# Half-height position keys in latent attention, and the gate multiplication one pass later

## What was changed

Three things. The keys' position part `KP` was two tiles of 128 partitions, each with the keys in one half and zeros in the other, so that a matmul over all 128 partitions picks the right head of the pair; it becomes one tile with the keys in both halves, without zeros, and the matmul takes only the 64 partitions of its head. Two memsets go. And in VectorE's loop the gate multiplication stands in pass 8 instead of pass 7.

```diff
--- before.py
+++ after.py
@@ -1558,7 +1558,7 @@
         row_ffn, _t = carve(_t, D)
         QP, _t = carve(16384, 4, SEQ)
         W_A2, _t = carve(17408, 512)
-        KP, _t = carve(17408, 2, SEQ)
+        KP, _t = carve(17920, SEQ)
         kpart = ffn_g[:, 0, :]
         part = scr[:, 0, :].rearrange("p (a b) -> p a b", a=4)
         junk, _t = carve(0, NT, D)
@@ -1686,10 +1686,11 @@
                 else:
                     pe.wait_ge(MX.roped, 1)
                     pe.wait_ge(MX.up_copied, 8)
+                half = slice(h % 2 * 64, h % 2 * 64 + 64)
                 for q, keys, cols in ((slice(0, P), slice(0, P), slice(0, P)),
                                       (slice(P, SEQ), slice(0, SEQ), slice(P, 384))):
                     pe.matmul(ps[4][:, cols], QN[:, h, q], KN[:, h, keys], start=True, stop=False)
-                    mm = pe.matmul(ps[4][:, cols], QP[:, h // 2, q], KP[:, h % 2, keys], start=False, stop=True)
+                    mm = pe.matmul(ps[4][:, cols], QP[half, h // 2, q], KP[half, keys], start=False, stop=True)
                 mm.then_inc(AT.scores, 1)
 
             def values(h):
@@ -1949,14 +1950,12 @@
             dve.tensor_tensor(GK, GK, LX, ALU.mult).then_inc(MX.kdec, 1)
             dve.wait_ge(IN.rope, 1)
             dve.wait_ge(IN.sin, 2)
-            dve.memset(KP[64:P, 0], 0.0)
-            dve.memset(KP[0:64, 1], 0.0)
-            dve.tensor_tensor(KP[64:P, 1], XB[64:P], cosT[64:P], ALU.mult)
+            dve.tensor_tensor(KP[64:P], XB[64:P], cosT[64:P], ALU.mult)
             for a, b in ((64, 96), (96, 64)):
                 ins = dve.tensor_tensor(kpart[a:a + 32], XB[b:b + 32], sinT[b:b + 32], ALU.mult)
             dve_link(ins)
-            dve_link(dve.tensor_tensor(KP[64:P, 1], KP[64:P, 1], kpart[64:P], ALU.subtract))
-            dve.tensor_copy(KP[0:64, 0], KP[64:P, 1]).then_inc(MX.keys_turned, 1)
+            dve_link(dve.tensor_tensor(KP[64:P], KP[64:P], kpart[64:P], ALU.subtract))
+            dve.tensor_copy(KP[0:64], KP[64:P]).then_inc(MX.keys_turned, 1)
             n = 0
             for bank, name, ks, slot in ((4, "q_norm", (0, 1), 8), (5, "q_norm", (2,), 10), (6, "kv2_norm", (0, 1), 11)):
                 n += len(ks)
@@ -2072,7 +2071,7 @@
                                   ALU.subtract).then_inc(AT.lo, 1)
 
             for n in range(11):
-                if n == 7:
+                if n == 8:
                     dve.wait_ge(MX.sigmoid, 1)
                     for i, (t, h, cols) in enumerate(HALVES):
                         if i < 3:
```

## What the kernel has to compute

```python
q = (rms_norm(c_q, q_norm) @ w_uq).reshape(B, S, MLA_HEADS, MLA_NOPE + MLA_ROPE)   # 8 x (128 + 64)
q_nope, q_pe = q[..., :MLA_NOPE], apply_rope(q[..., MLA_NOPE:], ...)
k_pe = apply_rope(k_pe, cos, sin)                                                 # one for all heads
s = (jnp.einsum('bqhd,bkhd->bhqk', qn_b, k_nope)
     + jnp.einsum('bqhr,bkr->bhqk', qp_b, k_pe)).astype(jnp.float32) * scale
...
p = jax.nn.softmax(s, axis=-1)
y_a = gla_branch(...) @ w_o_gla
y_b = mla_branch(...) @ w_o_mla
g_a, g_b = jnp.split(jax.nn.sigmoid(h @ w_gate + b_gate), 2, axis=-1)
mixed = (g_a * y_a + g_b * y_b) @ w_out
```

## The kernel as it stood

| | |
|---|---|
| time, median of 3 runs | 1283.02 us (1277.37 to 1284.11) |
| profiled execution: its own time, its span | 1283.02 us, 1281.2 us |
| mean granted TensorE clock | 0.987 |
| busy: TensorE, weight loads, VectorE, ScalarE, GpSimd | 94%, 85%, 56%, 55%, 69% |
| chain that ended last | TensorE 81%, VectorE 8%, ScalarE 3% |
| head loop (`scores` at L1691) | first start 986.0 us, last 1022.0 us |
| TensorE busy in 1000 to 1010, 1010 to 1020, 1020 to 1024.2 | 10.00, 10.00, 4.20 us |
| the two memsets at L1952 and L1953 | 0.27 us each, at 885.32 and 885.68 us |
| TensorE's wait at L1359 (near 543 us), granted clock of 540 to 545 and 545 to 550 | 4.2 us; 0.76 and 0.56 |

### Profiler output for the unedited kernel

One profiled execution on the slowest core, in us unless ns is written; L12 is line 12 of the kernel. 1 busy time (PEld: TensorE's weight loads), 2 busy tenths in 40 slices (PEclk: granted clock), 3 DMA queues, 4 the chain that ended last, 5 costly groups with the idle time before them and its releaser, 6 DMA issues.

```text
span 1281.2 us, 23414 instructions
## 1 busy us (share of the span) xinstructions
PE 1201.9 (94%) x8140; PEld 1084.9 (85%) x8140; DVE 721.3 (56%) x1483; ACT 705.4 (55%) x1317; POOL 883.3 (69%) x372
## 2 busy tenths in 40 slices
PE   5888899997899999799999999899999999999997
PEld 3887799876899999688899999788789887999996
DVE  4557736636466666854566666449335634434444
ACT  4766557655355555565565555665456445544442
POOL 3854733346598888543688888688778556888882
PEclk9999999999999999999999999999999999999999
DMA  6668622224766666422466666466557335666650
GB/s 228 188 147 152 195 83 84 76 76 147 224 183 195 191 187 199 145 83 66 148 184 194 191 188 194 139 208 183 164 163 218 128 114 150 179 186 187 185 165 33
DMA packets 61063, 203.46 MB, mean 159 GB/s; under 512 B 6320, under 2 KB 12592, under 8 KB 60864
## 3 DMA queue, kind: packets, MB, share of 16 engines
q1 hardware_dynamic: 53280, 192.96, 49.4%
q10 hardware_dynamic: 7712, 9.52, 3.7%
HBM read 198.26 MB, written 4.19 MB: 158 GB/s over the span
## 4 chain that ended last, share of the span: by engine, by line
PE 81%; DVE 8%; ACT 3%; issue 3%; POOL 1%; ACTq 1%; DVEq 0%; POOLq 0%
PE bank L180 19%; PE bank L181 18%; PE bank L182 18%; PE solve L182 5%; PE solve L181 5%; PE solve L180 5%; DVE xlo L324 1%; ACTq L1333 1%; POOL wlo L167 1%; PE bank L838 0%; ACT whi L163 0%; ACT xhi L318 0%; DVE area L733 0%; PE bank L1691 0%; DVE root_tmp L1247 0%
## 5 line engine op out<-in xcount | busy, mean ns | idle before, releaser
L167 POOL TENSOR_TENSOR wlo<-raw,whi 128x1024 fp32r<-128x1024 f32 x364 | 878.1, 2436 | 375.4 <-ACT whi L163 373.9
L163 ACT ACTIVATE whi<-raw 128x1024 fp32r<-128x1024 f32 x364 | 381.4, 1055 | 147.2 <-PE bank L182 131.5
L180 PE MATMUL bank<-xhi,whi 128*128 128x256 f32 x928 | 271.7, 293 | 14.0 <-DVE xlo L324 8.6
L181 PE MATMUL bank<-xlo,whi 128*128 128x256 f32 x928 | 265.8, 286 | 0.0
L182 PE MATMUL bank<-xhi,wlo 128*128 128x256 f32 x928 | 265.6, 286 | 0.0
L180 PEld LDWEIGHTS bank<-xhi,whi 128*128 128x128 f32 x928 | 181.1, 195 | 20.1 <-DVE xlo L324 10.0
L180 PE MATMUL bank<-whi,xhi 128*128 128x512 f32 (+2 forms) x456 | 178.4, 391 | 7.1 <-issue 4.0
L181 PEld LDWEIGHTS bank<-xlo,whi 128*128 128x128 f32 x928 | 181.2, 195 | 1.1
L182 PEld LDWEIGHTS bank<-xhi,wlo 128*128 128x128 f32 x928 | 181.1, 195 | 0.0
L182 PE MATMUL bank<-whi,xlo 128*128 128x512 f32 (+2 forms) x456 | 174.2, 382 | 0.0
L181 PE MATMUL bank<-wlo,xhi 128*128 128x512 f32 (+2 forms) x456 | 174.1, 382 | 0.0
(11 more groups left out here) (416 smaller groups left out, 1735.1 us busy)
## 6 DMA issues: line engine op xcount, KB each, us to landing
raw<-in_stream SPq DMA_DIRECT2D x364, 512.0 KB, 3.6
band_scratch<-band ACTq DMA_DIRECT2D x1, 3072.0 KB, 35.1
area<-band_scratch ACTq DMA_DIRECT2D x2, 1024.0 KB, 11.8
resid<-in_x SPq DMA_DIRECT2D x2, 512.0 KB, 5.4
scr<-in_row_b_gate ACTq DMA_DIRECT2D x1, 1024.0 KB, 4.6
out<-resid SPq DMA_DIRECT2D x4, 256.0 KB, 2.0
tab<-in_tabs ACTq DMA_DIRECT2D x1, 640.0 KB, 6.9
area<-in_row_final ACTq DMA_DIRECT2D x1, 512.0 KB, 5.6
```

What stands on the lines that cost most here:

```text
L163: act.activation(whi[:, n.s, :], raw[:, n.s, :], ACT.Copy).then_inc(hi_ready, 1)
L167: pool.tensor_tensor(wlo[:, n.s, :], raw[:, n.s, :], whi[:, n.s, :].bitcast(F32), ALU.subtract).then_inc(lo_ready, 1)
L180: nc.tensor.matmul(out_ap, a_hi, b_hi, start=start, stop=False)
L181: nc.tensor.matmul(out_ap, a_hi, b_lo, start=False, stop=False)
```

## Timing with the edit

The edit cost 1.1% of the run time.

| | before | changed |
|---|---|---|
| time, median of 4 runs each | 1282.44 us (1277.37 to 1284.11) | 1295.12 us (1294.34 to 1297.34) |
| ratio | | 1.0108, 95% interval 1.0078 to 1.0140 |
| profiled execution: its own time, its span | 1283.02, 1281.2 us | 1294.97, 1293.1 us |
| mean granted TensorE clock | 0.987 | 0.983 |

The kernel became 12.7 us slower by the medians; 7.2 us had been predicted. Nearly all of the difference of the two spans, 11.9 us, arises between the first score matmul (986.25 us before, 986.77 after) and the clock-keeping matmuls at L290 behind the output projections (1073.10 before, 1084.99 after): 86.85 us became 98.22, that is +11.4 us. The remaining 0.5 us had come up ahead of the stage. Behind it nothing differs: from L290 to the end both take 208.1 us.

The account below looks back on a forecast made before the run. TensorE was taken as the bound: 5.2 us of hole plus 2 us of clock gave +7.2 us against 1283.0, less about half a microsecond, 1289.7 us. Smaller-loss cases were 1285.7 and 1288.2 us; no upper end was given.

Parts of the forecast that it names:

- the wait before step 8: Head loop, ninth step: TensorE's first matmul waits for the four moved gate multiplications, starting at 1029.6 instead of 1024.25, 5.3 us.
- these don't move: Pass with the moved gate multiplications: head 7's exponentials stay in place, so the split can't begin before 1026.68 us.
- the clock: TensorE behind the new hole: the granted clock probably falls, 2 us added, 1.7 to 3.4 us with a chance of about 0.75.
- two earlier waits: TensorE idle 2.7 us near 826 and 4.2 us near 543; clock losses behind them 1.7 and 3.4 us.
- The position matmuls ... keep their columns; I expect no saving: Position matmuls in the head loop: 64 rows contracted instead of 128, same columns, so no saving was expected.
- half the time for half the rows: Position matmuls: in the strongest case against a 0.5% slowdown, 64 rows take half the time, saving 2.6 us over eight heads.
- two matmuls side by side: Position matmuls in the head loop: ruled out, since their neighbours use all rows and nothing can run beside them.
- a small wait that vanished: A later wait of 0.1 us, expected to go away once the hole is there.
- the two memsets: VectorE at 885 us: two memsets of 0.27 us each are removed while TensorE doesn't wait; the gain was called small.
- two times for smaller losses: Whole kernel: 1285.7 us if the clock holds and 64 rows take half the time, 1288.2 us if the clock alone holds.
- the half microsecond that is taken off: Whole time: about half a microsecond subtracted because the median lies near the upper end of its three runs.

## Afterwards

### Why the prediction was wrong

**The main cause of the measured slowdown.** Two costs of like size add up. Moving the gate multiplication one pass later makes TensorE wait for VectorE and then run at half clock: alone, it lengthened the stage from the first scores to the end of the output projections by 6.65 us. Contracting the position part over 64 rows amid matmuls over 128 makes TensorE pause at each change of height (the number of rows contracted): alone, it lengthened the same stage by 5.1 us. Both together lengthened it by 11.4 us, from 86.85 to 98.22; between the medians of the whole times (1282.44 and 1295.12 us) lie 12.7 us.

**Right in size, one premise by luck: the wait before step 8.** Step 8 is the first in which TensorE writes again the banks that the gate multiplications read. The prediction followed its first matmul back to the four multiplications, placed them behind that pass's split (the subtraction that gives `xlo`), and got a hole of 5.3 us. With the gate multiplication moved alone it was 5.27 us.

The split hangs on the exponentials of head 7, and the prediction said without a reason that these don't move. They could have moved. Before, the multiplications stood ahead of head 7's row maximum, which began at 1024.11 us, 1.08 us after its scores were done; moved, they let it begin 0.04 us after. But the last small instruction of the maximum (128 x 2 numbers) ended in both kernels when GpSimd's subtraction ended, and became 1.0 us longer. Timelines of GpSimd and VectorE, before:

```profile
1022.95 2.38 POOL L167 TENSOR_TENSOR wlo<-raw,whi 128x1024 fp32r<-128x1024 f32 x1 [2.92 <-ACT whi L163]
1024.11 0.28 DVE L2053 CUSTOM_DVE_ANT_0 area<-bank,tab 128x128 f32<-128x128 f32 x1
...
1024.78 0.58 DVE L2056 TENSOR_SCALAR att_stat<-att_stat 128x2 f32<-128x2 f32 x1
```

With the gate multiplication moved alone:

```profile
1026.43 2.35 POOL L167 TENSOR_TENSOR wlo<-raw,whi 128x1024 fp32r<-128x1024 f32 x1 [2.92 <-ACT whi L163]
1026.55 0.29 DVE L2053 CUSTOM_DVE_ANT_0 area<-bank,tab 128x128 f32<-128x128 f32 x1 [1.26 <-PE bank L1692]
...
1027.23 1.58 DVE L2056 TENSOR_SCALAR att_stat<-att_stat 128x2 f32<-128x2 f32 x1
```

In the changed kernel:

```profile
1028.30 2.36 POOL L167 TENSOR_TENSOR wlo<-raw,whi 128x1024 fp32r<-128x1024 f32 x1 [3.71 <-ACT whi L163]
```

GpSimd ends at 1025.33, 1028.78 and 1030.66 us; VectorE's small instruction at 1025.36, 1028.81 and (1029.68 + 1.01) 1030.69. So the exponentials stayed where they were against TensorE's step, for a reason that the prediction didn't have: with 0.58 us for the small instruction in both, the hole would have been about 4.3 us, an estimate from these rows.

In the changed kernel the hole was 4.50 us, since its two parts interact. With longer score blocks GpSimd is further along when the maximum comes, so the small instruction took 1.01 us instead of 1.58, and the chain behind it was 0.6 us shorter. The other 0.2 us are TensorE's own: from the end of the scores to its idleness it was busy for 1.40 us instead of 1.22. That VectorE and GpSimd get in each other's way is read from these coinciding ends, and no run separated the two engines.

**Right in kind, somewhat too large: the clock.** The prediction took 2 us for it, from 1.7 and 3.4 us behind two earlier waits, summed over windows of the granted clock. Behind the hole the granted clock stood at 0.50, the 1.2 GHz level, for about 3 us of TensorE's work; with the hole filled by matmuls that nobody reads it stayed at 1.00 and the next step took 2.86 us instead of 4.30. The price was 1.4 us. Summed over windows as the prediction did, it is 1.7 us (2 us at 0.64, 2 us at 0.50); the sum also counts about 0.3 us of idleness in which the clock had already fallen. The Trainium skill, "TensorE: Matmul & The Clock Gate", section "Why this matters for your kernels", advises against idle gaps between bursts of matmuls, since the clock then falls to half; the trace agrees, 0.50 after 4.5 us of idleness.

**Wrong: "The position matmuls ... keep their columns; I expect no saving", taken as no cost.** This is the step that failed. The 64-row matmuls did indeed save nothing. The prediction looked for a gain (half the time for half the rows, or two matmuls side by side), found none, and put down zero; a loss wasn't asked for. Measured, a full step of TensorE's loop over the heads went from 5.31 to 6.07 us, +0.76, with four changes between 128 and 64 rows per head. With the same matmuls ordered so that the height changes twice per head the step was 5.69 us, +0.38; with that order and all matmuls at 128 rows, 5.31. So the cost is 0.19 us per change, and not per matmul. It is alike both ways: into 64 rows the distance from one start to the next grew from 0.43 to 0.63 us, out of them from 0.22 to 0.41 and from 0.44 to 0.63.

The views of the weight loads (PEld) show how. Before:

```profile
1001.00 0.41 PEld L1692 LDWEIGHTS bank<-area 128*128 128x128 f32 x2
...
1001.21 0.59 PE L1692 MATMUL bank<-area 128*128 128x256 f32 x2
```

Changed:

```profile
1004.00 0.18 PEld L1693 LDWEIGHTS bank<-area 64*128 64x128 f32 x1 [0.33 <-issue]
1004.00 0.48 PE L1693 MATMUL bank<-area 64*128 64x256 f32 x1
...
1004.62 0.19 PEld L1701 LDWEIGHTS solve<-area 128*128 128x128 f32 x1 [0.33 <-issue]
```

At equal height the weights load 0.21 us ahead of their matmul, while the one before still streams. At a change the load begins only with its own matmul's row: at 1002.95, 1003.37, 1004.00 and 1004.62 us in this head, the last two times after 0.33 us of idleness. It no longer runs ahead, in either direction. The Trainium skill, "TensorEngine Tiling (Array Packing)", section "Key Properties", says that "Changing tiling mode (not just tile) drains the TensorE". By that rule the height of 64 is another mode than 128, and each change waits for the array to run empty; the runs agree, with 0.19 us each. That the array runs empty was not seen directly; what the runs show is that the price follows the number of changes.

The trace of the kernel before could have told it, where the linear attention's 64-row products stand between projections. The last projection matmul begins at 907.97 us, the first 64-row one at 908.28 and the next at 908.60: 0.31 and 0.32 us, where projection matmuls follow each other in 0.23 and the 64-row ones in 0.21. Together that is 0.19 us more. Behind the last 64-row one (909.90) projection matmuls begin at 910.21 and 910.55, 0.31 and 0.34 us, 0.21 us more. The weight loads sat idle for 0.35 and 0.33 us at these two changes, as in the head loop. So the price was about 0.2 us per change, to be multiplied by 32. The same rows answer the prediction's hope of half the time for half the rows: there a record of a 64-row matmul over 256 columns takes 0.21 us, as long as one of a 128-row score matmul (two records in 0.43). What is gained there comes from running in pairs: the first two begin at 908.28 and 908.29 us.

**The sum.** Predicted: 5.2 us of hole, 2 us of clock, nothing for the height, 7.2 in all. Found in the stage: 4.5 of hole, 1.3 of clock net of a small wait that vanished, 5.6 for the height (eight heads at 0.76 us, less 0.5 us in the first three, which absorbed short waits), 11.4 in all. Hole and clock were each 0.7 us smaller than predicted, which by luck hid a part of the missing 5.6. For the two memsets (0.27 us each) no gain shows: they lie a hundred microseconds ahead of the stage, where TensorE didn't wait, and the stage began no earlier (986.25 us before, 986.77 after); no run removed them alone.

**The forecast time.** 1289.7 us was forecast and 1295.12 measured. The direction came true. The 5.4 us between the two are the 5.6 us for the height that the sum lacked, less the 1.4 us that it had too much for hole and clock, and about 1.3 us of the medians' difference that lie outside the stage and stay unexplained. (The prediction's two times for smaller losses, 1285.7 and 1288.2, leave out the half microsecond that is taken off in 1289.7; with it they are 1285.2 and 1287.7.)

### What to carry to other kernels

The half-height matmuls saved nothing by themselves here, and strewn among full-height ones they cost 0.19 us at each change: in such a place keep the zeros, or at least put the half-height ones directly behind one another, and count changes, not matmuls. Work that frees an accumulation bank belongs ahead of the pass in which TensorE needs the bank again; moved one pass later it cost its own 2.5 us and all that stood ahead of it, 5.3 us in all. When an operation "can't save anything", price also how it may cost, from a place in the trace where it already occurs. When a premise says that something "doesn't move", look for what stood ahead of it and was taken away.

### What the hardware showed

Weight loads ran ahead of the running matmul between the score matmuls of equal height (by 0.21 us) and at none of the changes of height; a change from 128 to 64 rows and one back cost the same, 0.19 us, for heads in the lower and in the upper partitions alike (steps of 6.07 us for both). A TensorE idle for 4.5 us came back at half clock for about 3 us. A VectorE instruction on 128 x 2 numbers took 0.17 us in the one head of the kernel before where it ran just before GpSimd's large subtraction began (997.45 and 997.46 us), and 0.58 to 2.13 us in the seven where it ran beside one.
